# RMS norms of a resident transformer stack: scale from a matmul with ones, a root and a reciprocal

## The diff under test

Each norm's sum of squares is made by one matmul with a full matrix of ones, which leaves the sum on all partitions at once. ScalarE takes the square root of it (with the mean's factor and epsilon folded in), VectorE the reciprocal of 128 x 256 values into SBUF. The columns, mean, power and spread stay for the norms inside the attention alone. ScalarE computes one small root ahead of the last product (`sqrt_ahead`). The second to last product of a section multiplies by `w_low` first, and the load into its slot waits for that pass instead of the whole product; the chunk is then split whole instead of in halves. ScalarE's split for the fourth product of the next section moves behind its loop over the 16 blocks.

```diff
@@ sync
+            for m, c in enumerate(SECTIONS):
...
+                for s in range(4):
+                    if s == 2:
+                        sp.wait_ge(sem("low_passed"), m + 1)
+                    else:
+                        sp.wait_ge(product_done, c + s - 3)
+                    load(c + s, s)
...
@@ tensor
+            def product_low_first(c, s, x):
+                pe.wait_ge(low_ready, c + 1)
+                pe.wait_ge(summed, c - 3)
+                for kt in range(KB):
+                    mm = low_unit(s, kt, x, False, start=(kt == 0))
+                mm.then_inc(sem("low_passed"), 1)
+                for kt in range(KB):
+                    mm = nc.tensor.matmul(acc[s][:, :], w_high[:, s, kt * P:(kt + 1) * P], x[:, kt, :, :],
+                                          start=False, stop=(kt == KB - 1), skip_group_check=True)
+                mm.then_inc(product_done, 1)
...
+            def sums_everywhere(part, first, last):
+                return nc.tensor.matmul(extra[:, 0:TOKENS], ones, part, start=first, stop=last, skip_group_check=True)
...
-            def stat_post(m, r):
+            def stat_post(m):
                 pe.wait_ge(sem("squared"), squares_post(m) + KB)
-                column_sums(sq[:, 1, :], False, True).then_inc(sem("square_added"), 1)
-                spread(r)
+                sums_everywhere(sq[:, 1, :], False, True).then_inc(sem("square_added"), 1)
...
             def last_products(c, m):
-                for s in range(3):
+                for s in range(2):
                     product(c + s, s, inner)
+                product_low_first(c + 2, 2, inner)
                 product_last(c + 3, 3, inner, m)
...
@@ scalar
-            def norm_input(n, c):
+            def norm_input(n, c, stats):
                 for b in range(KB):
                     act.wait_ge(sem("h_ready"), KB * (n - 1) + b + 1)
                     input_high(n, b)
                     square(h[:, b, :], squares_pre(n) + b, b, lambda: None)
-                    if b == KB // 2:
-                        high(c + 3, 3)
+                high(c + 3, 3)
+                pre_root_of(n, stats)
+
+            def post_root_of(m):
+                act.wait_ge(sem("square_added"), squares_post(m) + KB)
+                nc.scalar.activation(post_root[:, :], extra[:, 0:TOKENS], ACT.Sqrt, bias=eps, scale=1.0 / D)\
+                    .then_inc(sem("post_root_ready"), 1)
+
+            def pre_root_of(n, stats):
+                act.wait_ge(sem("stat_done"), stats)
+                nc.scalar.activation(pre_root[:, :], extra[:, 0:TOKENS], ACT.Sqrt, bias=eps, scale=1.0 / D)\
+                    .then_inc(sem("pre_root_ready"), 1)
+
+            def sqrt_ahead():
+                nc.scalar.activation(small[:, 75:76], eps, ACT.Sqrt)
...
                 def last(b, s):
+                    sqrt_ahead()
                     if more:
-                        high_half(c0 + b + AHEAD, 0)
+                        ahead(c0 + b, s)
                     square(acc[s][:, 0:TOKENS], squares_post(m) + b, s,
                            lambda: act.wait_ge(product_done, c0 + b + 1))
-                    if more:
-                        high_half(c0 + b + AHEAD, 1)
                     nc.scalar.activation(branch[:, b, :], acc[s][:, 0:TOKENS], ACT.Copy,
                                          scale=column(G_POST + KB * m + b)).then_inc(sem("gained"), 1)
+                    post_root_of(m)
...
@@ vector
-            def norm(m, n, r, c):
-                if c is not None:
-                    low_half(c + 2, m, 0)
-                mean(r, D, NORM_EPS, "square_added", squares_post(m) + KB)
-                if c is not None:
-                    low_half(c + 2, m, 1)
-                dve.wait_ge(sem("spread_done"), r + 1)
+            def norm(m, n, c):
+                dve.wait_ge(sem("post_root_ready"), m + 1)
+                V.reciprocal(post_scale[:, :], post_root[:, :]).then_inc(sem("post_scale_ready"), 1)
+                dve.wait_ge(sem("post_scale_ready"), m + 1)
                 late = []
                 for i, (b, width) in enumerate(NORM_GROUPS):
-                    scale = extra[:, 0:TOKENS].unsqueeze(1).to_broadcast([P, width, TOKENS])
+                    scale = post_scale[:, :].unsqueeze(1).to_broadcast([P, width, TOKENS])
...
-            def norm_scale(r, sd, copied):
-                mean(r, D, NORM_EPS, "stat_done", sd + 1)
-                scale_out(r, copied, scale_pre[:, :])
+            def norm_scale(n, copied):
+                dve.wait_ge(sem("pre_root_ready"), n + 1)
+                V.reciprocal(scale_pre[:, :], pre_root[:, :]).then_inc(sem("scale_ready"), 1)
+                dve.wait_ge(sem("scale_ready"), copied + 1)
...
                 for s in range(3):
                     one(KB // 4 - 1, s)
+                if more:
+                    ahead(c0 + KB - 1, 3)
```

More of the change, by code:

```diff
@@ L67 @@
 CHUNKS = C_LAYER2 + LAYERS * N_LAYER2
+SECTIONS = (C_MLP0, C_QKV, C_MLP1, C_LAYER2, C_LAYER2 + N_LAYER2)
 AHEAD = 3
@@ L75 @@
 NORM_GROUPS = [(0, 1), (1, 1)] + [(b, 2) for b in range(2, KB, 2)]
-STAT_AT, SPREAD_AT = 0, 6
+STAT_AT = 0
 LATE = 4
@@ L180, in build @@
         lam_vectors = prob_t[:, :, 0:256]
-        small = sb("small", [P, 74])
+        small = sb("small", [P, 76])
+        post_root = sb("post_root", [P, TOKENS])
+        post_scale, pre_root = turned, swapped
         minus_half = sb("minus_half", [P, TB])
@@ L200, in build @@
         subln_gain, neg_sinks, unused = small[:, 38:40], small[:, 40:72], small[:, 72:74]
+        eps = small[:, 74:75]
         def psum_bank(name):
@@ L268, in _ @@
             sp.dma_start(lam_vectors, lambdas).then_inc(sem("lambdas_landed"), 16)
-            with sp.Fori(1, LOADED // 4) as i:
+            group = 1
+            for m, c in enumerate(SECTIONS):
+                with sp.Fori(group, c // 4) as i:
+                    for s in range(4):
+                        sp.wait_ge(product_done, 4 * i + (s - 3))
+                        load(4 * i + s, s)
+                for s in range(4):
+                    if s == 2:
[3 more added lines that the diff above has]
+                    load(c + s, s)
+                group = c // 4 + 1
+            with sp.Fori(group, LOADED // 4) as i:
                 for s in range(4):
@@ L290, in _, with low_unit @@
             first_of = [0]
-            def low_unit(s, kt, x, stop):
+            def low_unit(s, kt, x, stop, start=False):
                 return nc.tensor.matmul(acc[s][:, TOKENS:], w_low[:, s, kt * P:(kt + 1) * P], x[:, kt, 0, :],
-                                        start=False, stop=stop, skip_group_check=True)
+                                        start=start, stop=stop, skip_group_check=True)
             def product(c, s, x, units=UNITS, ready=None, hooks=None):
@@ L328, in product_last @@
                 pe.wait_ge(sem("square_added"), squares_post(m) + KB - 1)
-                column_sums(sum_sq[:, :], True, False)
+                sums_everywhere(sum_sq[:, :], True, False)
             def product_first(c, n):
@@ L393, in spread, with stat_pre @@
                 mm.then_inc(sem("spread_done"), 1)
-            def stat_pre(n, copied):
-                pe.wait_ge(sem("scale_ready"), at(copied))
+            def sums_everywhere(part, first, last):
+                return nc.tensor.matmul(extra[:, 0:TOKENS], ones, part, start=first, stop=last, skip_group_check=True)
+            def stat_pre(n):
+                pe.wait_ge(sem("post_root_ready"), n)
                 pe.wait_ge(sem("square_added"), squares_pre(n) + KB)
-                sum_over_features(sum_sq[:, :], "stat_done")
-            def stat_post(m, r):
+                sums_everywhere(sum_sq[:, :], True, True).then_inc(sem("stat_done"), 1)
+            def stat_post(m):
                 pe.wait_ge(sem("squared"), squares_post(m) + KB)
-                column_sums(sq[:, 1, :], False, True).then_inc(sem("square_added"), 1)
-                spread(r)
+                sums_everywhere(sq[:, 1, :], False, True).then_inc(sem("square_added"), 1)
             def scores(u, bank, pairs, q_ready):
@@ L458, in out_section, with mlp_section @@
                 last_products(c0 + KB - 4, m)
-            def mlp_section(c0, split0, n, r, m):
+            def mlp_section(c0, split0, n, m):
                 def quarter(q, first, last):
@@ L464, in quarter @@
                         product_first(c, n)
-                        product(c + 3, 3, xs, hooks={STAT_AT: lambda: stat_pre(n, n), SPREAD_AT: lambda: spread(r)})
+                        product(c + 3, 3, xs, hooks={STAT_AT: lambda: stat_pre(n)})
                     with pe.Fori(int(first), KB // 4) as i:
@@ L497, in stat_of_input @@
                 pe.wait_ge(sem("square_added"), KB)
-                column_sums(sum_sq[:, :], True, False)
-                column_sums(turned[:, :], False, True).then_inc(sem("stat_done"), 1)
+                sums_everywhere(sum_sq[:, :], True, False)
```

(76 more changed lines are left out.)

## What the kernel has to compute

```python
def rmsnorm(x, g):
    xf = x.astype(jnp.float32)
    y = xf * lax.rsqrt(jnp.mean(xf * xf, axis=-1, keepdims=True) + RMS_EPS)
    return (y * g.astype(jnp.float32)).astype(x.dtype)
...
for layer in range(DEPTH):
    hn = rmsnorm(h, norm_mix_pre[layer])
    ...                                  # gMLP and short convolution, or dilated attention
    h = h + rmsnorm(mix, norm_mix_post[layer])
    f = squared_relu_mlp(rmsnorm(h, norm_mlp_pre[layer]), w_up[layer], w_down[layer])
    h = h + rmsnorm(f, norm_mlp_post[layer])
...
def hybrid_layer(...):                   # twice
    proj = rms_norm(x, pre_w) @ w_in
    ...                                  # differential, sliding window and latent attention, gates
    return x + rms_norm(y @ w_out, post_w)
```

## Where the time went without the edit

| what | value |
|---|---|
| time, median of 3 (lowest to highest) | 3119.56 us (3118.34 to 3119.57) |
| profiled execution: own time, span | 3119.79 us, 3118.1 us |
| granted TensorE clock, mean share | 0.989 |
| TensorE matmul busy | 3032.2 us (97%) |
| VectorE, ScalarE, GpSimd busy | 2190.6, 1458.1, 284.3 us |
| split of one chunk, mean: ScalarE L771, VectorE L1190 | 1908 ns, 2285 ns |
| TensorE waiting for GpSimd's power before the spread (L391 for L1155), all norms | 11.4 us in 9 waits |
| post norm at the very end: last square starts, first scaling starts | 3100.61 us, 3103.57 us |

### Its profile

How to read it: one execution, slowest core, us unless ns; L and a number is a source line. 1 busy time by engine, 2 the same in 40 slices (tenths; PEclk the granted TensorE clock), 3 DMA queues, 4 the chain that set the end, 5 groups by cost and what they waited for, 6 DMA issues and landing times. The chain is left out here.

```text
span 3118.1 us, 48135 instructions
## 1 busy us (share of the span) xinstructions
PE 3032.2 (97%) x17715; PEld 2661.8 (85%) x17715; DVE 2190.6 (70%) x2926; ACT 1458.1 (47%) x1842; POOL 284.3 (9%) x191
## 2 busy tenths in 40 slices
PE   8999999999999999999999999999899989999997
PEld 7888888888888888888888888888788878788887
DVE  6876765767666687766856666676879755889664
ACT  5334534434334555545433333345656445656443
POOL 0002300000001400004000000003200004100003
PEclk9999999999999999999999999999999999999999
DMA  6555455555555444444555555555344435344434
GB/s 236 187 178 188 166 189 189 183 194 188 189 189 189 158 173 165 173 162 162 189 189 189 189 188 188 189 189 189 147 178 149 162 119 192 141 176 156 149 135 175
DMA packets 76554, 548.28 MB, mean 176 GB/s; under 512 B 8480, under 2 KB 8992, under 8 KB 10656
## 3 DMA queue, kind: packets, MB, share of 16 engines
q1 hardware_dynamic: 76448, 546.81, 48.4%
HBM read 544.68 MB, written 2.10 MB: 175 GB/s over the span
## 5 line engine op out<-in xcount | busy, mean ns | idle before, releaser
L771 ACT ACTIVATE w_high<-raw 128x2048 fp32r<-128x2048 f32 x506 | 965.5, 1908 | 1103.0 <-DMA raw<-stream 1102.1
L287 PE MATMUL acc<-xs,w_high 128*128 128x512 f32 x4947 | 1247.6, 397 | 15.5 <-ACT w_high L922 9.4
L1190 DVE TENSOR_TENSOR w_low<-raw,w_high 128x2048 fp32r<-128x2048 f32 x506 | 1156.1, 2285 | 97.5 <-ACT w_high L771 94.4
L287 PEld LDWEIGHTS acc<-xs,w_high 128*128 128x128 f32 x4947 | 912.2, 190 | 205.4 <-ACT w_high L922 9.4
L287 PE MATMUL acc<-inner,w_high 128*128 128x512 f32 x2976 | 714.9, 392 | 2.8 <-DVE inner L1276 2.8
L294 PE MATMUL acc<-xs,w_low 128*128 128x256 f32 x4962 | 684.8, 283 | 0.0
L294 PEld LDWEIGHTS acc<-xs,w_low 128*128 128x128 f32 x4962 | 657.1, 192 | 23.8
L287 PEld LDWEIGHTS acc<-inner,w_high 128*128 128x128 f32 x2976 | 547.5, 189 | 109.7 <-DVE inner L1276 3.7
L1209 DVE TENSOR_REDUCE y<-acc 128x256 f32<-128x512 f32 x406 | 280.0, 690 | 497.8 <-PE acc L294 496.6
L294 PEld LDWEIGHTS acc<-inner,w_low 128*128 128x128 f32 x2976 | 381.4, 191 | 14.6
L294 PE MATMUL acc<-inner,w_low 128*128 128x256 f32 x2976 | 385.8, 282 | 0.0
(11 more groups left out here) (163 smaller groups left out, 1388.4 us busy)
## 6 DMA issues: line engine op xcount, KB each, us to landing
raw<-stream SPq DMA_DIRECT2D x514, 1024.0 KB, 4.8
h<-x_t SPq DMA_DIRECT2D x4, 512.0 KB, 8.1
out<-h SPq DMA_DIRECT2D x4, 512.0 KB, 2.6
raw<-stream SPq DMA_DIRECT2D x2, 512.0 KB, 7.3
consts<-tables SPq DMA_DIRECT2D x1, 960.0 KB, 16.0
branch<-w_spatial SPq DMA_DIRECT2D x1, 512.0 KB, 16.8
branch<-b_spatial SPq DMA_DIRECT2D x1, 512.0 KB, 17.6
prob_t<-lambdas SPq DMA_DIRECT2D x1, 256.0 KB, 17.7
```

The lines of the kernel that those rows point to most:

```text
L287: nc.tensor.matmul(acc[s][:, :], w_high[:, s, kt * P:(kt + 1) * P], x[:, kt, :, :], start=(kt == first_of[0]), stop=False, skip_group_chec ...
L771: nc.scalar.activation(w_high[:, s, 0:units * P], raw[:, s, 0:units * P], ACT.Copy)\
L1190: V.tensor_tensor(w_low[:, s, 0:units * P], raw[:, s, 0:units * P], w_high[:, s, 0:units * P], ALU.subtract).then_inc(low_ready, 1)
```

## On the chip

Change in run time: +0.48%.

The changed kernel takes 3135.21 us (median of 5, 3131.24 to 3135.94) against 3119.56 (median of 5, 3117.4 to 3119.96). The ratio is 1.0048, with a 95% interval of 1.0038 to 1.0059: it is slower by about 15 us, where some 8 us less had been forecast.

The account below looks back on a forecast made before the run. TensorE, busy 97% of the span, was taken as the bound, with gains only in its waits at norms: 4 us post norms, 1.5 pre norms, 2 to 3 clock, about 8 us off in sum; 3112 us, range 3101 to 3122.

Parts of the forecast that it names:

- a sum over the chain alone: Post norms, last square to first scaling: square 0.36, matmul 0.61, root 0.42, reciprocal 1.2, handing over 0.4, about 3.0 us.
- The reciprocal: VectorE's reciprocal of 256 values, the open term: about 1.2 us at 4 ns an element, 0.42 at a copy's pace.
- The prediction's other side: Reciprocal at 8 ns or more an element, over 2.1 us, eats the chain's saving; kernel at about 3123 us.
- The post chains: Post norms: VectorE's split ends near 340.3, then the reciprocal; scaling 0.8 us earlier, 4 us in five norms.
- The last norm: Chain at the very end, 2.96 us with no chunk to split: hardly gains.
- The pre norms: Pre norms lose mean, power and spread: some 0.3 us less each, 1.5 us in all.
- The clock: TensorE's clock staying up in some norms because the wait is shorter: some 2 to 3 us gained.

## Review

### Why the prediction was wrong

**The main cause.** In the loop of a norm VectorE scales the branch two blocks at a time, adds it to `h` and splits `h` for TensorE, while GpSimd adds up the squares. The change moved the scale from PSUM to SBUF. After that an add of GpSimd could no longer run beside the scaling for nothing: one add in each pair of blocks held up a split (1.03 us instead of 0.48) or a scaling (1.24 instead of 0.69). One pair of blocks took 2.55 us instead of 1.99, and the three products that wait for the blocks 21.0 us instead of 19.2 in each of five norms. With the scale put back in PSUM, and everything else of the change kept, the kernel took 3119.8 us, as before the change (ratio 1.0001), instead of 3135.2. With the scale copied to SBUF in the kernel before, and nothing else of the change, it took 3136.2. With GpSimd's adds of the pre norms' squares cut from 256 columns to 2, and the scale in SBUF as changed, it took 3118.4. The operand's place and the adds are both needed for the loss.

The Trainium skill states this on its page "SBUF — State Buffer", sections "SBUF: two separate sides" and "Who interferes with whom": a VectorE instruction with two SBUF inputs contends with a GpSimd instruction that reads SBUF, and whichever starts first holds the shared ports for its whole length, while a VectorE instruction with at most one SBUF input, outside the modes that use two ports, does not contend. This case's trace agrees: 1.03 us for the split that met an add of 0.74, 0.48 for the one that met none, and 0.70 us at most for a scaling that reads PSUM beside the same adds.

**The step that failed: a sum over the chain alone.** The prediction counted the steps from the last square to the first scaling and took the loop behind it as it was. No term stood for the scaling's operands, although the diff replaces `extra` by `post_scale` in that very line. In the profiled executions the norms took 16.4 us longer after the change. 9.0 of these were lost in that loop; another 2.8 were lost between the sum behind it and the second product from there, and these went away with the scale in PSUM too (41.5 us after, 38.7 before, 38.2 with the scale in PSUM).

**The reciprocal: the right worry, too small.** It had been put at 1.2 us for 256 values, from 4 ns an element between two and four elements. It measured 1.75 us, which is 6.2 ns an element from 163 ns at two elements: (1750 − 163) / 254. The prediction's other side, 3123 us if it took over 2.1 us, was too low for a kernel with both costs. With one multiply and add in its place, which leaves the division out, the twelve reciprocals were worth 16.2 us with the scale in SBUF (3135.2 to 3119.1) and 13.4 with it in PSUM (3119.8 to 3106.4). So they ate what the shorter chain would have given: without them and with the scale in PSUM the kernel is 0.43% faster than before, with them it is level. Either cost alone left the change at no gain; both together made it slower.

**The post chains: right in three norms, wrong in two.** The forecast was a scaling 0.8 us earlier in five norms. At the three ends of the mixers and attention it came 0.8 to 1.0 us earlier (3.6 to 3.8 us after the last product instead of 4.4 to 4.75). That the size fits is partly luck: in the first norm the reciprocal was to start 2.3 us after the last product and take 1.2, and it started after 1.8 and took 1.75. And the 4.18 us from the last square to the first scaling, read in the first norm, did not hold in all five. There GpSimd's power had itself been held up, behind a half split of VectorE:

```profile
339.58 1.22 DVE L1202 TENSOR_TENSOR w_low<-raw,w_high 128x1024 fp32r<-128x1024 f32 x1
339.74 1.62 POOL L1155 TENSOR_TENSOR small<-small,minus_half 128x2 f32<-128x2 f32 x1 [3.16 <-DVE small L1222]
```

It took 1.62 us in the three norms where the half split began first, and 0.70 in the two at the MLP ends, where the power began first; there the old chain took only 2.9 us, and the new one takes 3.5. At these two ends the scaling came 2.6 and 1.5 us later (5.96 and 4.87 us after the last product instead of 3.35 and 3.34). VectorE has to add the last product to the branch there, and the change put the whole split of 2.29 us ahead of that add. With the add put first, both took 4.36 us. The last norm, which was hardly to gain, got 0.5 us longer (3.47 us from the last square to the first scaling instead of 2.96).

**The pre norms: worse, not better.** Mean, power and spread went, and some 0.3 us less in each was expected. From the start of the sum to the finished scale it took 3.55 to 3.63 us, where it had taken 2.9 to 3.1. The split for the fourth product now comes behind the loop and stands in front of the reciprocal on VectorE, here in the first norm after the change, where the root was ready at 365.0:

```profile
363.57 2.29 DVE L1229 TENSOR_TENSOR w_low<-raw,w_high 128x2048 fp32r<-128x2048 f32 x1 [1.45 <-ACT w_high L805]
365.78 1.75 DVE L1297 RECIPROCAL scale_pre<-swapped 128x256 f32<-128x256 f32 x1
367.56 0.69 DVE L1238 TENSOR_REDUCE y<-acc 128x256 f32<-128x512 f32 x1
```

With the scale in PSUM and the same order this split was over before the root was ready, and the step took 2.89 us with the reciprocal in it. So it is the longer loop, and not the new place alone, that put the split in the way.

**The clock: no gain to be had there.** Some 2 to 3 us of the forecast were to come from TensorE's clock staying up in some norms, the wait being shorter. No run shows that term. The five waits for the first normed block were 20.0 us after the change, 4 us each, and the clock fell behind all five: in the first norm a 128 x 512 matmul took 0.63 us at 345.6 and 0.40 from 346.7 on. It fell behind all five in the kernel without reciprocals too, where these waits were 2.45 to 2.65 us. Behind the second norm it fell once more after the change, from about 1101 us, after a wait of 2.55 us that ended at 1099.4 and was 1.43 us long before the change; it also did behind the fourth and the fifth (from about 2234 and 2692 us). The stretches after the change (from:to, length, the busy time of TensorE, of its weight loads, of VectorE, ScalarE and GpSimd, then the granted clock, the DMA share and GB/s):

```profile
1096.90:1099.40 2.50, 0.00 (x0) 0.00 (x0) 1.98 (x5) 2.44 (x4) 0.00 (x0) 1.00 1.02 429
1101.00:1107.50 6.50, 5.90 (x16) 4.22 (x15) 5.72 (x9) 4.49 (x7) 0.00 (x0) 0.50 0.27 115
```

At 0.50 (1.2 instead of 2.4 GHz) eight matmuls took 3.97 us there, against some 2.1 before the change. With the reciprocals out the second drop came behind none of the norms, and the four products behind the sum of the second norm fell from 33.6 to 30.6 us.

**What stays open.** A few us of difference between kernels of the same norms are not assigned; the single run with the add put first settles its chains, not its time. The product that multiplies by `w_low` first and the later place of ScalarE's split were not tried alone. The kernels without reciprocals scale by 1.0, so the numbers behind it differ; no run shows whether that bears on the time.

### What to carry to other kernels

When an edit moves an operand between PSUM and SBUF, read again every instruction that uses it, and what GpSimd does at that time: here nine multiplies per norm, as long as before by themselves, made the kernel 0.5% slower, because GpSimd's adds could no longer run beside them for nothing. Price a full-width reciprocal from a full-width row, or by a run; from a few elements it came out a third too low. And a shorter chain is worth only what its consumers, the loop behind it and the work queued in front of its last step, leave of it.

### What the runs showed of the hardware

A reciprocal of 128 x 256 float32 on VectorE took 1.75 us, where a multiply and add of that size took 0.29 us (0.43 into PSUM) and a copy from PSUM 0.42. A VectorE multiply with both inputs in SBUF ran at its full pace, 0.69 us for 128 x 512, where no long GpSimd add met it. Behind an add of 0.85 us that had begun first it took 1.24 us, and a split of 0.48 us with two SBUF inputs took 1.03. The other way round, a GpSimd power of 0.70 us took 1.62 behind a VectorE split that had begun first. With one of the multiply's inputs in PSUM, three GpSimd adds ran in 2.84 us beside the loop and no multiply was longer. A load of ScalarE's table took 1.28 us.
